# Gathering the tokens of two experts at once, experts without a loop, and reordered products around them

**Trace summary.** One profiled execution on the slowest core, in us unless ns is written; L12 is line 12 of the kernel. 1 busy time (PEld: TensorE's weight loads), 2 busy tenths in 40 slices (PEclk: granted clock), 3 DMA queues, 4 the chain that ended last, 5 costly groups with the idle time before them and its releaser, 6 DMA issues.

```text
span 1722.7 us, 23738 instructions
## 1 busy us (share of the span) xinstructions
PE 1669.3 (97%) x8895; PEld 1417.0 (82%) x8895; DVE 1338.8 (78%) x1217; ACT 990.1 (57%) x866; POOL 299.9 (17%) x395
## 2 busy tenths in 40 slices
PE   8999899999999999999999999999999999999994
PEld 8887879999888788788888888888888888888883
DVE  4778774454566877698888888898898888898895
ACT  4224334443321443577777777777777777776772
POOL 7817510890400751000000000000000000000000
PEclk9999999999999898899999999999999999999997
DMA  8431375555444136599899899999999999998990
GB/s 277 146 124 56 123 239 191 182 187 174 136 125 140 60 123 216 197 372 377 316 367 378 318 364 359 341 357 357 348 363 348 354 368 326 371 368 326 355 377 36
DMA packets 224705, 454.10 MB, mean 264 GB/s; under 512 B 7323, under 2 KB 69837, under 8 KB 224637
## 3 DMA queue, kind: packets, MB, share of 16 engines
q1 hardware_dynamic: 223024, 448.33, 73.1%
q0 software_dynamic: 1504, 4.82, 1.0%
q10 hardware_dynamic: 108, 0.03, 0.0%
HBM read 452.09 MB, written 1.05 MB: 263 GB/s over the span
## 4 chain that ended last, share of the span: by engine, by line
PE 87%; DVE 4%; POOL 3%; issue 2%; ACT 2%; DMA 0%; DVEq 0%; POOLq 0%; SPq 0%; ACTq 0%
PE bank L1027 80%; PE bank L1463 2%; PE bank L1530 1%; ACT split L801 1%; PE bank L1107 1%; PE bank L1251 1%; PE bank L1261 1%; DVE y_l L1971 1%; PE bank L1549 1%; PE bank L1550 0%; PE bank L1114 0%; POOL ys L743 0%; POOL stat L656 0%; DVE h_t L1623 0%; DVE stat L1613 0%
## 5 line engine op out<-in xcount | busy, mean ns | idle before, releaser
L1609 DVE TENSOR_TENSOR split<-raw,split 128x2048 fp32r<-128x2048 f32 x336 | 768.5, 2291 | 111.2 <-ACT split L801 106.8
L801 ACT ACTIVATE split<-raw 128x2048 fp32r<-128x2048 f32 x336 | 645.2, 1923 | 198.9 <-PE bank L1027 198.9
L1027 PE MATMUL bank<-split,xe_h 128*128 128x512 f32 x1792 | 576.0, 393 | 1.1 <-DVE xe_l L1936 1.1
L1027 PEld LDWEIGHTS bank<-split,xe_h 128*128 128x128 f32 x1792 | 337.2, 188 | 72.7 <-DVE split L1609 2.0
L1027 PE MATMUL bank<-split,xe_l 128*128 128x512 f32 x896 | 349.5, 390 | 0.0
L1027 PE MATMUL bank<-split,et_h 128*128 128x512 f32 x896 | 286.7, 391 | 3.2 <-DVE et_l L1957 2.1
L655 POOL TENSOR_SCALAR stat<-stat 128x1 f32<-128x1 f32 (+1 forms) x10 | 1.9, 194 | 1161.8 <-DVE stat L1617 1157.1
L1027 PEld LDWEIGHTS bank<-split,et_h 128*128 128x128 f32 x896 | 169.1, 189 | 38.9 <-DVE et_l L1957 2.3
L1027 PEld LDWEIGHTS bank<-split,xe_l 128*128 128x128 f32 x896 | 168.9, 188 | 33.6
L1027 PE MATMUL bank<-split,et_l 128*128 128x512 f32 x448 | 175.1, 391 | 0.0
L1601 DVE TENSOR_TENSOR split<-raw,split 128x2048 fp32r<-128x2048 f32 x33 | 79.2, 2402 | 80.8 <-ACT split L793 80.7
(11 more groups left out here) (407 smaller groups left out, 2274.9 us busy)
## 6 DMA issues: line engine op xcount, KB each, us to landing
raw<-in_moe_w_gate_dram SPq DMA_DIRECT2D x112, 1024.0 KB, 5.6
raw<-in_moe_w_up_dram SPq DMA_DIRECT2D x112, 1024.0 KB, 6.2
raw<-in_moe_w_down_dram SPq DMA_DIRECT2D x112, 1024.0 KB, 5.6
raw<-in_w_in_dram SPq DMA_DIRECT2D x36, 1024.0 KB, 5.2
raw<-in_ffn_w_gate_dram SPq DMA_DIRECT2D x11, 1024.0 KB, 5.3
raw<-in_ffn_w_up_dram SPq DMA_DIRECT2D x11, 1024.0 KB, 5.4
raw<-in_ffn_w_down_dram SPq DMA_DIRECT2D x11, 1024.0 KB, 5.0
raw<-in_w_o_dram SPq DMA_DIRECT2D x8, 1024.0 KB, 5.0
```

Of the source, the lines that this page charges most:

```text
L801: act.activation(whi[(N_SPLIT + j) % SPLIT], raw[s], ACT.Copy).then_inc(S("hi_full"), 1)
L1027: ins = pe.matmul(dst, lhs, rhs, start=start, stop=stop)
L1609: dve.tensor_tensor(wlo[m], raw[s], whi[m].bitcast(F32), ALU.subtract).then_inc(S("lo_full"), 1)
```

**Timings so far.**

| what | before |
|---|---|
| median of the timed runs | 1723.06 us |
| profiled execution, its own time | 1724.44 us |
| profiled execution, its span | 1722.7 us |
| TensorE matmuls busy | 1669.3 us (97%) |
| VectorE / ScalarE / GpSimd busy | 1338.8 (78%) / 990.1 (57%) / 299.9 (17%) us |
| read from HBM | 452.09 MB, 263 GB/s over the span |
| experts: start of the first gather to the last matmul | 699.04 to 1704.7 us |
| chain of waits at the end: last statistics end, next instruction of VectorE starts | 1709.09, 1712.91 us |
| GpSimd idle in layer 1, ended by the softmax sums | 93.3 us, up to 561.18 |

**Reference program.**

```python
h = x
for l in range(DEPTH):                                   # 2 layers
    proj = h @ w_in[l]                                   # (256, 1024) @ (1024, 4804)
    u, hq, hf, hi, hg, cq, ckv, kidx, widx, gates = jnp.split(proj, split_at, axis=-1)
    y_ssm, y_hg, y_att = s5_branch(u, ...), hgrn2_branch(hq, hf, hi, hg, ...), dsa_branch(cq, ckv, kidx, widx, ...)
    g = jax.nn.sigmoid(gates).reshape(bsz, seq, 3, 1024)
    mixed = g[:, :, 0] * y_ssm + g[:, :, 1] * y_hg + g[:, :, 2] * y_att
    h = layer_norm(ALPHA * h + mixed @ w_o[l], ln_g[l, 0], ln_b[l, 0])
    ffn = swiglu(h, ffn_w_gate, ffn_w_up, ffn_w_down) if l % 2 == 0 else moe_ffn(h, ...)
    h = layer_norm(ALPHA * h + ffn, ln_g[l, 1], ln_b[l, 1])

def moe_ffn(x, router, wg, wu, wd):                      # 8 experts of 1024 x 3584, top 2 of 8
    logits = (xt @ router)
    top_val, top_idx = lax.top_k(logits, 2)
    top_w = jax.nn.softmax(top_val, axis=-1)
    for e in range(8):
        gate_e = jnp.sum(jnp.where(top_idx == e, top_w, 0.0), axis=-1)
        out = out + gate_e[:, None] * swiglu(xt, wg[e], wu[e], wd[e])
```

**Change tried.** Two experts form a pair. The matrix `sel` gets 256 columns (128 places for each expert of the pair), and one gather of 32 matmuls with 256 columns fills `xe_h` and `xe_l` for both. The products of the experts themselves keep their shapes. The loop over experts is written out (four pairs); only a second pass, taken if an expert has more than 128 tokens, keeps a loop.

```diff
-        gather_order = [(("xe", 0), 6), (("xe", 1), 1), (("xe", 2), 3), (("xe", 3), 2)]
+        gather_order = [(("xe", i), b) for i, b in enumerate((6, 1, 3, 2, 0, 7, 6, 1))]
...
             start(Expert(second, None))
-            with nc.Fori(0, NE - 1, engines=[eng.engine], hint_back_edge=True) as e:
-                body(Expert(second, e))
-            body(Expert(second, NE - 1, last=True))
+            if second:
...
+            else:
+                for pair in range(NE // 2 - 1):
+                    body(Expert(second, pair, 0)), body(Expert(second, pair, 1))
+            body(Expert(second, NE // 2 - 1, 0, last=True)), body(Expert(second, NE // 2 - 1, 1, last=True))
...
-                for i in range(4):
-                    src, kk = (ht_h, ht_l)[i // 2], 4 * (i % 2)
+                for i in range(8):
+                    src, kk = (ht_h, ht_l)[i // 4], 2 * (i % 4)
                     b = room_e(x, "xe", i)
-                    for k in range(4):
+                    for k in range(2):
                         for tb in range(TB):
-                            ins = pe.matmul(b[:, P * k:P * k + CAP], src[:, tb, P * (kk + k):P * (kk + k + 1)],
+                            ins = pe.matmul(b[:, 2 * CAP * k:2 * CAP * (k + 1)], src[:, tb, P * (kk + k):P * (kk + k + 1)],
                                             sel[:, tb, :], start=tb == 0, stop=tb == TB - 1)
                     done_e(x, ins, "xe", i)
...
+                    if g == GR_MOE - 2 and half == 0:
+                        turned_e(x, g + 1)
```

The last transposes of an expert (of `ea`) so move ahead of the second half of the down products of the group before. On ScalarE and VectorE the copies out of the gather's banks (`gathered`) run once per pair, eight banks of 256 columns by two, and only one of the first three splits of the next expert's weights stands ahead of the scaling of `y`:

```diff
                 if not x.last:
-                    gathered(x)
-                    hi_e(x, "g", 0, 0, ahead=1), hi_e(x, "g", 0, 1, ahead=1)
-                act.wait_ge(S("gslot"), x.it + 1)
+                    hi_e(x, "g", 0, 0, ahead=1)
+                act.wait_ge(S("gslot"), x.times(1, 1))
...
                 if not x.last:
-                    hi_e(x, "u", 0, 0, ahead=1)
+                    hi_e(x, "g", 0, 1, ahead=1), hi_e(x, "u", 0, 0, ahead=1)
```

In layer 1, five chunks of the gate projection (0, 1, 3, 4, 5) are computed as three products of high and low parts instead of one float32 product; ScalarE makes the high part, GpSimd the low one:

```diff
+            early = tuple((("gate", l, c), "lq" if c == 4 else "pT") for c in (0, 1, 3, 4, 5)) if l > 0 else ()
...
+            def low_by_pool(*name):
+
+                n, (m, home) = job_at[name], div_at[name]
+                pool.wait_ge(S("high_made"), m + 1)
+                pool.tensor_tensor(low[n % RAW], raw[n % RAW], high[home].bitcast(F32), ALU.subtract
+                                   ).then_inc(S("low_by_pool"), 1)
...
                 def gate(c, halves=(0, 1)):
-                    by_column(("gate", l, c), ("gate", l, c), halves)
+                    if ("gate", l, c) in pool_at:
+                        by_column_3(("gate", l, c), (hT_h, hT_l), halves)
+                    else:
+                        by_column(("gate", l, c), ("gate", l, c), halves)
```

In both layers the last product of the SSM branch's gating moves from GpSimd to VectorE, one more attention quarter stands ahead of the SSM products, and the products with `w_o` finish one token block after the other:

```diff
-                y_attention(0), y_attention(1)
+                y_attention(0), y_attention(1), y_attention(2)
                 pe.wait_ge(S("ys_low"), L)
-                y_ssm(0), y_attention(2), y_ssm(1), y_attention(3), y_ssm(2), y_ssm(3)
+                y_ssm(0), y_attention(3), y_ssm(1), y_ssm(2), y_ssm(3)
 
                 for pr in range(2):
-                    for kh in range(2):
-                        w = parts(("wo", l, 2 * pr + kh), 4)
-                        for tb in range(TB):
-                            b = bank_for("wo", l, 2 * pr + tb) if kh == 0 else bank[plan[("wo", l, 2 * pr + tb)][0]]
+                    for tb in range(TB):
+                        b = bank_for("wo", l, 2 * pr + tb)
+                        for kh in range(2):
+                            w = parts(("wo", l, 2 * pr + kh), 4)
```

Around the router, the first splits of expert weights stand later on ScalarE and VectorE, the first two experts' columns of `sel` are made straight from `rank`, and three steps of the ranking become one. At the end, the value that decides on a second pass is loaded into VectorE's register before the pass instead of after it, and the last layer norm takes both token blocks together:

```diff
+            for half in range(2):
+                for tb in range(TB):
+                    link(dve.tensor_scalar(sel[:, tb, CAP * half:CAP * half + CAP], places[:, 0:CAP],
+                                           rank[:, tb, half:half + 1], None, ALU.is_equal))
...
+            most = dve.value_load(over_i[0:1, 0:1], min_val=0, max_val=T)
             run_pass(dve, 0, pass_start, expert)
-            dve.wait_ge(S("over_ready"), 1)
-
-            with dve.If(dve.value_load(over_i[0:1, 0:1], min_val=0, max_val=T) > CAP):
+            with dve.If(most > CAP):
```

More of the change, by code:

```diff
@@ L355, in divided @@
         def divided(l):
+            early = tuple((("gate", l, c), "lq" if c == 4 else "pT") for c in (0, 1, 3, 4, 5)) if l > 0 else ()
             return (
-                (("u", l), "pT"), (("hq", l), "kv"), (("hf", l), "pT"), (("hv", l), "kv"),
+                (("u", l), "pT"), (("hq", l), "kv"), (("hf", l), "pT"), (("hv", l), "kv"), *early,
                 (("gate", l, 9), "pT"), (("gate", l, 10), "qT"), (("gate", l, 11), "pT"),
-                (("wout", l, 2, 0), "lq"), (("wout", l, 2, 1), "qT"), (("wout", l, 0), "pT"),
+                (("wout", l, 2, 0), "lq"), (("wout", l, 2, 1), "kv"), (("wout", l, 0), "qT"),
                 (("wo", l, 0), "ssm"), (("wo", l, 1), "hT"), (("wo", l, 2), "pT"), (("wo", l, 3), "lq"))
-        N_DIV = len(divided(0))
-        div_at = {name: (N_DIV * l + i, home) for l in range(DEPTH) for i, (name, home) in enumerate(divided(l))}
+        div_at = {name: (m, home) for m, (name, home) in enumerate(divided(0) + divided(1))}
+        by_pool = [name for name in div_at if name[0] == "gate" and name[2] < 9]
+        pool_at = {name: m for m, name in enumerate(by_pool)}
+        dve_at = {name: m for m, name in enumerate(n for n in div_at if n not in pool_at)}
         def wide(ap, shape):
@@ L405, in __call__, with expert_order @@
                 self.eng.wait_ge(self.sem, self.start + self.n)
-        gather_order = [(("xe", 0), 6), (("xe", 1), 1), (("xe", 2), 3), (("xe", 3), 2)]
-        def expert_order(last):
+        gather_order = [(("xe", i), b) for i, b in enumerate((6, 1, 3, 2, 0, 7, 6, 1))]
+        def expert_order(gathers):
             order = [(("g", 0), 0), (("u", 0), 2)]
@@ L422, in expert_order, with pair_order @@
                     order += [(("y", 0), 4), (("y", 1), 5)]
-            if not last:
+            if gathers:
                 order += gather_order
             return order + [(("sc", q), (7, 6, 3, 1)[q]) for q in range(4)]
+        def pair_order(last):
+            return [((half,) + label, b) for half in range(2) for label, b in expert_order(half == 1 and not last)]
         def numbered(order):
@@ L434, in hybrid_kernel, with __init__, times @@
         gather_plan, gather_uses = numbered(gather_order)
-        body_plan, body_uses = numbered(expert_order(False))
-        last_plan, last_uses = numbered(expert_order(True))
+        body_plan, body_uses = numbered(pair_order(False))
+        last_plan, last_uses = numbered(pair_order(True))
         class Expert:
-            def __init__(self, second, e, last=False):
-                self.e, self.last, self.start = e, last, e is None
-                self.it = second * NE + (0 if e is None else e)
+            def __init__(self, second, pair, half=0, last=False):
+                self.pair, self.half, self.start = pair, half, pair is None
+                self.last = last and half == 1
+                self.gathers = half == 1 and not last
                 self.second = second
-                self.plan = gather_plan if e is None else last_plan if last else body_plan
+                self.plan = gather_plan if pair is None else last_plan if last else body_plan
+                self.in_last = last
+            def times(self, k, more=0):
+                n = k * (self.second * NE + self.half) + more
+                return n if self.pair is None else self.pair * (2 * k) + n
             def at(self, *label):
-                b, k = self.plan[label]
-                n = bank_uses[b] + k + self.second * (gather_uses[b] + (NE - 1) * body_uses[b] + last_uses[b])
+                b, k = self.plan[label if self.start else (self.half,) + label]
+                n = bank_uses[b] + k + self.second * (gather_uses[b] + (NE // 2 - 1) * body_uses[b] + last_uses[b])
                 if not self.start:
-                    n = self.e * body_uses[b] + (n + gather_uses[b])
+                    n = self.pair * body_uses[b] + (n + gather_uses[b])
                 return b, n
@@ L708, in _ @@
                     rotations(0)
+                else:
+                    for c in (0, 1, 3, 4, 5):
+                        low_by_pool("gate", l, c)
                 for tb in range(TB):
@@ L845, in _ @@
                 evac(hv, ("hv", l), by(256))
+                if l > 0:
+                    high_part("gate", l, 0)
                 act.activation(hgs, by(256)(full(act, "hg", l)), ACT.Sigmoid).then_inc(S("hg_sig"), 1)
@@ L860, in _ @@
                 gate(0)
+                if l > 0:
+                    high_part("gate", l, 1)
                 for i in range(2):
@@ L872, in _ @@
                     evac(relu_s[:, o:o + n], ("idx", l, i), lambda b: b[:, 0:n], func=ACT.Relu)
+                if l > 0:
+                    high_part("gate", l, 3)
```

(116 more changed lines are left out.)

119 lines of the change are left out of this document (69 added, 50 removed).

**Effect.** The kernel now needs 0.96% less time.

The changed kernel took 1706.54 us (median of 5 runs, 1703.33 to 1708.41) against 1722.95 us for the kernel before (median of 5, 1717.79 to 1724.53). The ratio is 0.9904, with a 95% interval of 0.9889 to 0.9919. It is about 1% faster, half of what was forecast, and lies just above the forecast's range. Single executions of the kernel before took 1717.3 to 1725.5 us, the longer ones mostly at a lower mean granted clock, and the one that was profiled is among the longer ones (1724.44 us at 0.985, the changed kernel's trace at 0.989), so that a part of what the two traces differ by is clock.

A forecast was written before the change was run, and what follows sets the result against it. The prediction took TensorE to bound the kernel where the change acts, unless transfers take over. Its terms summed to about 34 us, less 2 for new stalls, giving 1691 us, range 1678 to 1704.

The forecast's parts named there:

- TensorE bounds the experts' stretch: Experts' stretch: TensorE is busy 119.55 of 120 us, so work it drops shortens the kernel, unless the transfers take over.
- One gather for two experts costs as much as one for one: Expert gathers: 256 columns cost the same as 128, so four gathers of eight fall away, 15 us.
- Five gate chunks as products of parts, 5 us: Layer 1: 32 float32 matmuls, 7.10 us, become 48 of parts, 5.8 us; 6.7 us off TensorE, 5 counted.
- Waits on the branch sums, 3 of 4.5 us: TensorE's waits on the branch sums, 4.5 us, shorten; 3 us counted as gain.
- Waits on the layer norm, 2 us: TensorE's waits on the layer norm, 4.8 us, shorten; 2 us counted as gain.
- The wait for the low part of y, 3.1 us, of which 2 gained: TensorE's waits for the low part of y, 3.1 us, shorten; 2 us counted as gain.
- 2 us off for new stalls: Gathers: 2 us taken off the gain, as a gather's eight banks must be emptied between splits.
- Last transposes, router steps and later splits, 5 us together: The last transposes, the router's shorter ladder and the later splits give 5 us together.
- The end, 2 to 3 us: The earlier register load and the joined layer norm give 2 to 3 us.
- Writing the loop out gives nothing: Loop over experts: writing it out gains nothing, since no wait stands at its edge.
- If the transfers' ceiling is 357 GB/s: Experts' transfers: a pair wants about 362 GB/s; with a 357 ceiling half the gather's gain is lost, giving 1699 us.

**Why it gained half of what was forecast.**

The main cause: the change also moved the split of the next expert's second gate half behind the scaling of `y`, on ScalarE and on VectorE. That made TensorE wait twice for low parts at each of seven handovers, 14 times and 10.1 us by its waits, and it cost 8.8 us net of the `y` wait that it removed. That is over half of the 15.5 us by which the forecast was too low. With the old order of these splits alone put back into the changed kernel, seven experts took 860.2 us instead of 869.0; with the new order alone put into the kernel before, they took 880.7 instead of 871.6 and the kernel became 10.5 us slower. The seven experts as a whole went only from 871.6 to 869.0 us. In timed runs the old order put back gained 4.6 us by the ratios, with intervals that overlap, so the 8.8 us rest on the traces.

Point by point, in the order of the prediction:

- **TensorE bounds the experts' stretch, and what it no longer issues comes off the end: right, as long as the order of the other engines' work stays.** Doubling the number of gather matmuls in the changed kernel (64 of 128 columns instead of 32 of 256) made it 12.4 us slower by the ratios and 11.0 by the spans, with the waits unchanged.
- **One gather for two experts costs as much as one for one, so four fall away and 15 us are gained: right in kind, a little too large.** 32 matmuls took 3.80 us with 128 columns and 3.83 with 256. The gain measured by undoing it is 11.0 to 12.4 us for four, of which 3.4 us each for the three in the seven-expert stretch. Of the fourth, 0.9 us shows; that the rest is hidden in TensorE's waits behind the first gather is argued.
- **Five gate chunks as products of parts, 5 us: right.** Undoing them alone moved the next stage by 4.5 us. The Trainium skill, "FP8 and Floating Point Precision", section "TensorE Precision Notes", says that a true float32 product makes four passes through the array. With 256 columns a plain float32 matmul took 0.222 us (7.10 / 32) and one of the parts' kind 0.120 (11.52 / 96), a factor of 1.85 and not four, and the measurement decides; by an estimate from that page, with one pass at 0.120 us, this term would have been about 48 us and not 6.7.
- **Waits on the branch sums, 3 of 4.5 us: wrong, 0.5 us in layer 1, which the clock alone would explain (0.98 there before, 1.00 after).** The wait of 4.5 us over both layers went, and two others came, 6.4 us together: 3.5 us for GpSimd's `yg` ahead of the gating product, and 2.9 us for `mixed_l`. GpSimd's steps up to that `yg` took 12.2 us in layer 1 instead of 9.1, with VectorE making low parts beside them; that this is the reason is argued and was not isolated.
- **Waits on the layer norm, 2 us, and the router's shorter steps: right in their own stage, but hardly kept.** From the end of the products with `w_o` to the first gather it is 18.8 us instead of 22.1; 2.5 of these 3.3 us were lost again right behind the gather, by the wait for GpSimd told below.
- **The wait for the low part of y, 3.1 us, of which 2 gained: this is the step that failed.** It counts what the moved splits free and puts what they delay at nothing. The two splits, one on ScalarE and one on VectorE, were themselves needed next: TensorE's next products of the new expert stand right behind the return to the tokens, which takes it 1.8 us, and the divided weights for them, and for the products behind them, came later. The gain of 2 us was a loss of 8.8. With the old order put back the `y` wait was 3.9 us, no shorter than before.
- **2 us off for new stalls, where eight banks must be emptied: the wrong place.** That the three later gathers cost little of it is read from the waits, none of which is for their banks. The stalls came at the handover of every expert, with or without a gather, and after the first gather: VectorE waited for GpSimd to scale `h_t` before it copied the gathered tokens, so the time to the first expert product grew from 4.9 to 7.4 us. The old order of the splits alone left it at 7.4; with GpSimd's scaling no longer held behind the first selection as well, it was 4.9 us again, 2.5 us less in the trace, while the timed runs of the two kernels do not separate.
- **Last transposes, router steps and later splits, 5 us together: about right in size, in part by luck.** The last expert became 4.4 us shorter: two waits of TensorE went, 2.1 us for the low part of its last transposed values and 1.1 us for a split at its start, and one of 0.6 us for `ea` came. About 1.7 us more, an estimate, is clock: 0.83 over the last 10 us of the expert's products in the trace of before, 1.00 in the changed one. In three of the seven experts ahead of it the moved transposes brought a new wait for `ea`, 1.8 us in all, behind VectorE's making of `sel`.
- **The end, 2 to 3 us: 1.7 us.** From the last statistics to VectorE's next instruction it is 2.9 us instead of 3.8; an idle time of 2.79 us in it, for which the profile shows no wait, stayed although the register was loaded ahead.
- **Writing the loop out gives nothing, as no wait stands at its edge: right in the stretch, off by about 1 us behind it.** With the loop kept, seven experts took 868.6 us, but the eighth took 102.8 us instead of 101.6, with one more wait of TensorE for a split, which the kernel before had too (1.1 us).
- **If the transfers' ceiling is 357 GB/s, half the gather's gain is lost, and the time is 1699: wrong as a mechanism.** They ran at 366 GB/s over 120 us in the changed kernel, and with the old order of the splits the same weights passed in 860.2 us, at 359 GB/s on average.

Not tried: giving back the branch-sum order alone, so that its 0.5 us is read from two traces and not isolated.

**What to carry to other kernels.**

When a diff moves a piece of work out of the way of one wait, ask at once who needs the moved piece and when, and price that wait beside the one removed. An engine that waits in order for a result should find, ahead of that wait, whatever work is already possible: here ScalarE idled 1.93 us with a 1.92 us split standing behind the idle time. And busy time doesn't tell the whole price: in the seven experts TensorE was busy for 857.1 us with the new order and 854.5 with the old one, for the same matmuls. The time between two fixed marks of the program told what the experts really gained.

**What the hardware showed beside.**

VectorE can stand still for the whole of a GpSimd instruction. In layer 1 of the changed kernel GpSimd makes a low part (first line, GpSimd's timeline), and one product of two tiles in SBUF on VectorE, 0.42 us each otherwise, takes as long (VectorE's timeline):

```profile
482.25 4.71 POOL L686 TENSOR_TENSOR low<-raw,high_pT 128x2048 fp32r<-128x2048 f32 x1 [16.63 <-ACT high_pT L812]
```

```profile
479.11 0.42 DVE L1742 TENSOR_TENSOR lk<-hk,hR 128x256 f32<-128x256 f32 x1
...
482.51 4.74 DVE L1742 TENSOR_TENSOR lk<-hk,hR 128x256 f32<-128x256 f32 x1
...
489.76 0.42 DVE L1742 TENSOR_TENSOR lk<-hk,hR 128x256 f32<-128x256 f32 x1
```

It ends 0.3 us after GpSimd's. The same happened at 502.43 (4.75 us), and a step with one tensor input was held too (GpSimd's timeline and VectorE's, then VectorE's in the kernel before, which makes no low part on GpSimd there):

```profile
529.44 4.61 POOL L686 TENSOR_TENSOR low<-raw,high_lq 128x2048 fp32r<-128x2048 f32 x1
```

```profile
529.73 4.40 DVE L1787 TENSOR_SCALAR score<-work 128x128 f32<-128x128 f32 x1
```

```profile
533.30 0.23 DVE L1724 TENSOR_SCALAR score<-work 128x128 f32<-128x128 f32 x1
```

All three came again in every run that makes these low parts on GpSimd. Not every step is held: VectorE's searches for the largest scores kept their 0.28 to 0.30 us each beside the low part at 524.95. The Trainium skill, "GPSIMD Engine Reference", section "Specifications", says that GpSimd shares its interfaces to SBUF with VectorE, with contention for VectorE's instructions that have two inputs in SBUF or run in a 2-port performance mode; the trace agrees for two inputs, and shows that the wait can last for the whole instruction. Why the step with one input was held, no run here shows. The five chunks still gained 4.5 us.

In the other direction GpSimd's own small steps stretched. The third step of the SSM branch's gating, 1.30 us in layer 1 of the kernel before, took 3.2 us in the changed one, where VectorE makes low parts beside it. That VectorE is the reason is argued from the timelines and was not isolated.
